# Preparing the tokens of later segments during the projections, in an encoder layer on one Trainium2 core

## The chip, the core and the metric

The kernel runs on one core of one Trainium2 chip. TensorE (PE in the profile) multiplies matrices; its weight loads are listed apart as PEld. VectorE (DVE), ScalarE (ACT) and GpSimd (POOL) work element by element, and SyncE (SP) issues transfers (DMAs). Each engine runs its own instructions in order and waits for the others on semaphores. The metric is the device time of one execution in microseconds (us). Three runs of the kernel before took 1991.27, 1995.37 and 1997.64 us: the median is 1995.37 us.

## What is computed

One transformer encoder layer in float32, over 1024 prompt tokens and 512 sample tokens of width 1024. The same 16 learned meta tokens stand ahead of both sequences.

```
h    = rmsnorm(x, norm1_g)                       # x: (tokens, 1024)
proj = h @ w_in                                  # (1024, 2304), split into qa ka va qb kb vb
qa, ka, qb, kb = rmsnorm of each 64-wide head    # times a gain per column
oa = neighbourhood attention(qa, ka, va)         # 8 heads, windows of a grid 64 wide
ob = windowed attention(qb, kb, vb)              # 8 heads over 2 shared key heads, +-128 tokens
x  = x + [rmsnorm(oa), rmsnorm(ob)] @ w_out
x  = x + (silu(h2 @ w_gate) * (h2 @ w_up)) @ w_down     # h2 = rmsnorm(x, norm2_g)
```

The change touches the first four lines and nothing else. An rmsnorm divides by the root of the mean square; for the heads that mean is itself a product, with a 128x128 matrix `head_mean` that averages over each group of 64 rows.

## The kernel before

**Precision.** A float32 product is computed as three products of a faster format (fp32r): a tensor is split into a high part (a copy in fp32r) and a low part (the tensor less its high part). `wh`, `wl` are the parts of a block of `w_in`; `hth`, `htl` those of the normed and transposed tokens. `product` (L384, L385, L386) issues high by high, low by high, high by low. One 128x512 block of the projection is thus 8 chunks of the inner dimension by 3, 24 matmuls. The head averages are an exception: one matmul of plain float32 (L2016), which the trace shows as two.

**Stages.** The 1536 tokens are three segments of 512: g = 0 and 1 are the prompt, g = 2 the sample; the 16 meta tokens ride along with segment 0. The order is: norm of segment 0, projection of 0, norm of 1, projection of 1, attention of the prompt, norm of 2, projection of 2, attention of the sample; then the output projection and the feed-forward part, which take most of the time and which the change leaves alone.

**A norm** takes a segment in tiles of 128 tokens. ACT squares and sums a tile (L1155) and takes the root (L1158); DVE inverts it (L1538) and scales the tile (L1541); PE turns it in 8 transposes (L1983); ACT copies the result out of PSUM as `hth` (L1168) and DVE takes the low part `htl` (L1554). At its end all engines meet (`phase_end`), so no product of a projection starts before its whole norm is done, and no norm of a segment before the products of the last one have let go of `hth`. Three squares of segment 1 are done ahead, during the last half steps of segment 0.

**A projection** is 18 half steps, numbered H = 0 to 17 here. H = 0 to 7 are blocks of queries; from 8 on, even ones are keys and odd ones values. In a half step
- PE does the 24 matmuls (`products`) and then, for the half step before, the head averages (L2016) or the transposes of the values (L2024, L2028) (`after`);
- ACT copies the weights of two half steps later (`wh`, L1186), copies the block out of PSUM (`raw`, L1220), squares it (`sq`, L1221), and takes the root of the averages (`rt`, L1251); in a pair of query half steps both roots come after both squares;
- POOL takes the weights' low part (`wl`, L995);
- DVE inverts the root (L1591) and multiplies block, gain and inverse into the queries `qm` (L1601); for values and keys it takes low parts (L1607, L1615), of which ACT makes the high ones (L1258, L1267).

`raw` has two buffers, so the copy L1220 of half step H waits for L1601 of half step H-2. A query half step is in step with PE when this loop over ACT and DVE closes in time.

**The end of the prompt's attention.** The last heads' outputs are scaled by POOL (L1056) with sums that go through DRAM: ACT copies them (L1315), SP stores them (L842) and spreads them over the partitions (L852). These outputs lie in `qm`, and two of the eight chunks of the sample's `htl` share their memory: `htl` waits for the scaling.

Of the kernel before, what the change touches and what calls it, by code (L numbers as in the profile page):

```python
# [12 lines left out]
P = 128  # L13
# [51 lines left out]
def hybrid_encoder_layer(nc, x_prompt, x_sample, meta_tokens, t5_table, norm1_g, w_in, qn_a_g, kn_a_g,  # L65
# [32 lines left out]
    head_mean = r("head_mean", [P, P])  # L98
    eps = r("eps", [P, 1])
# [24 lines left out]
    s = Region(qm_at[1])  # L124
# [7 lines left out]
    xt, g1 = [], []  # L132
    for g in range(NSEG):
        s = Region(qm_at[g])
        xt.append([s(f"xt{g}{i}", [P, D]) for i in range(3)])
        g1.append(s(f"g1_{g}", [P, D]))
# [14 lines left out]
    junk1 = [at("junk1p", [P, D], F32, qm_at[2] + 4 * (SEG + META) * 4), at("junk1s", [P, D], F32, tmp)]  # L151

    sq_of, rt_of = [], []
    for n, where in (("p", qm_at[2]), ("s", v_at + 4 * 1280 * 4)):
        s = Region(where)
        sq_of.append([s(f"sq_{n}{i}", [P, SEG + META]) for i in range(2)])
        rt_of.append([s(f"rt_{n}{i}", [P, SEG + META]) for i in range(2)])

# [12 lines left out]
    sq_kv = at("sq_kv", [P, SEG], F32, s.offset)  # L171
    logit = s("logit", [P, 2 * GROUP, KEYS])
# [66 lines left out]
    rt_dram = nc.dram_tensor("rt_dram", [16, 16, P], F32, kind="Internal").ap()  # L239

    with ExitStack() as ctx:
# [21 lines left out]
        g_in = sem("g_in")  # L263
        ss_done = sem("ss_done")
# [10 lines left out]
        squared = sem("squared")  # L275
        v_copied = sem("v_copied")
# [116 lines left out]
        order = ["norm0", "norm1", "norm2"]  # L393
# [4 lines left out]
        def norm_tiles(g):  # L398

            first = 0 if g == 0 else 5 + 4 * (g - 1)  # L400
            src = x_of["sample"] if g == 2 else x_of["prompt"]
            t0 = 0 if g == 2 else g * SEG
            tiles = [(first + i, P, i * P, src[t0 + i * P:t0 + (i + 1) * P, :]) for i in range(4)]
            if g == 0:
                tiles.append((first + 4, META, SEG, meta_tokens[:, :]))
            return tiles

        def pairs(eng, body):

            body(0, "q", 0)  # L410
            with eng.Fori(1, 4) as i:
                body(i, "q", i)
            body(4, "kv", 0)
            with eng.Fori(1, 4) as i:
                body(i + 4, "kv", i)
            body(8, "kvb", 0)
# [8 lines left out]
        def squares(g, kind):  # L425

            if g and kind == "kvb":
                return [sq_kv], [rt_kv]
            return sq_of[g // 2], rt_of[g // 2]

# [7 lines left out]
        def units(g, kind, slot):  # L438
# [5 lines left out]
            return [(0, SEG, bank[slot], bank[4 + slot])]  # L444

# [262 lines left out]
        def _(sp):  # L708
            def norm_first(g, tiles=(0, 1, 2), gain_at=0):

                for k in tiles:
                    m, rows, _, src = norm_tiles(g)[k]
                    sp.dma_start(xt[g][m % 3][0:rows, :], src).then_inc(x_in[m % 3], 16)
                    if k == gain_at:
                        sp.dma_start(g1[g][:, :], norm1_g.broadcast_to((P, D))).then_inc(g_in, 16)

            def norm_rest(g):
                for m, rows, _, src in norm_tiles(g)[3:]:
                    sp.wait_ge(turned, 2 * (m - 3) + 2)
                    sp.dma_start(xt[g][m % 3][0:rows, :], src).then_inc(x_in[m % 3], 16)  # L720
# [27 lines left out]
            def weight_loads(g):  # L748
                if g == 0:
                    sp.wait_ge(line_out, 16 * 7)  # L750
                for it in range(1, 9):
                    kind, i = ("q", it) if it < 4 else ("kv", it - 4) if it < 8 else ("kvb", 0)
                    if g == 0 and it == 8:
                        norm_first(1)
                    for slot in range(2):
# [4 lines left out]
                        if g == 1 and 2 * it + slot - 2 < 9:  # L760
                            lay_out_b(2 * it + slot - 2)

            with nc.allow_non_contiguous_dma("bias rows of 31 and per-head gains"):
                sp.dma_start(ident[:, :], c_ident).then_inc(ident_in, 16)
                norm_first(0)
# [14 lines left out]
                norm_rest(0)  # L780
# [89 lines left out]
            def attention_loads(seq):  # L870
# [5 lines left out]
                for h in range(first, end):  # L876
# [8 lines left out]
                    if h % 2 == 1 and h > first + 1:  # L885
                        spread_sums(h // 2 - 1)
                    if h in (18, 20):
# [4 lines left out]
                if seq == "prompt":  # L892
                    sp.wait_ge(scored, first_tile(end - 1))
                    norm_first(2, (0, 1), 2)
                store_sums(end // 2 - 1)
                if seq == "prompt":
                    sp.wait_ge(scored, first_tile(end))
                    norm_first(2, (2,), 2)
# [4 lines left out]
            norm_rest(1)  # L903
            phase_end(sp, END_OF["norm1"])
# [3 lines left out]
            sp.wait_ge(o_done, TILES["prompt"][1] // GROUP)  # L908
            first_weights(2)
            norm_rest(2)  # L910
            phase_end(sp, END_OF["norm2"])
# [76 lines left out]
        def _(pool):  # L988
            pool.memset(line_a[:, :], 0.0).then_inc(line_zero, 1)

            def project(g):
                def weight_lo(it):
                    for slot in range(2):
                        pool.wait_ge(w_hi, 18 * g + it * 2 + slot + 1)
                        pool.tensor_tensor(wl[slot][:, :, :], wraw[slot][:, :, :], f32(wh[slot][:, :, :]),  # L995
                                           ALU.subtract).then_inc(w_lo, 1)

                def body(it, kind, i):
                    if kind != "kvb":
                        weight_lo(it + 1)  # L1000

                weight_lo(0)
                phase_end(pool, END_OF[f"norm{g}"])
                pairs(pool, body)
# [66 lines left out]
            def attention(seq):  # L1071
# [33 lines left out]
                if seq == "prompt":  # L1105
                    keep_meta(first_tile(end) // GROUP - 1)
                for pair in range(end // 2 - ahead, end // 2):
# [4 lines left out]

            for g in (0, 1):
# [37 lines left out]
        def _(act):  # L1151
            def norm_root(g, m, rows):
# [1180 lines left out]
```

## Time and profile before

| | us |
|---|---|
| median of three runs | 1995.37 |
| lowest, highest | 1991.27, 1997.64 |
| span of the profiled execution | 1992.9 |
| PE busy in the span | 1868.3 (94%) |
| DVE, ACT, POOL busy | 1301.1, 996.6, 951.9 |

The profile is of one execution, and its span runs from its first to its last instruction; the start and end around it come to about 2.5 us against the median of the runs. PE is busy 94% of the span, so time can be lost or gained where PE idles, or where its work changes. The profile also gives the clock that the chip granted to TensorE (PEclk, 1 being full speed, 2.4 GHz, and one half 1.2 GHz): a busy PE at half clock gives half the work. A row of the timeline gives start, duration, engine, line, operation, the tiles written and read, the count merged into the row, and in brackets how long the engine had been idle before it and who released it.

### The profile page before, as it was taken

Reading aid. Unit: us, or ns where it says so; the run is one execution under the profiler, and the core shown is the slowest. Engines: PE = TensorE matmul, PEld = TensorE weight load, DVE = VectorE, ACT = ScalarE, POOL = GpSimd, SP = SyncE. Lnnn points to the kernel's source line nnn. Section 1 sums busy time; section 2 is a strip of 40 time slices with the busy share of each in tenths; the row PEclk is TensorE's granted clock in tenths of the full one; section 3 lists DMA queues with packets and bytes.
Section 4 is the critical chain, followed back from the end, with each engine's and each line's share of the span. In section 5 each row is a group of like instructions: output and inputs, shape, how many; then the busy total and the mean of one; then the engine's idle time right before and its main releaser. Section 6 shows DMA issues by size and latency. Waiting matters only on the chain.

```text
span 1992.9 us, 35832 instructions
## 1 busy us (share of the span) xinstructions
PE 1868.3 (94%) x12047; PEld 1678.4 (84%) x12047; DVE 1301.1 (65%) x2349; ACT 996.6 (50%) x2069; POOL 951.9 (48%) x807
## 2 busy tenths in 40 slices
PE   5995998999699997997899999999999999999998
PEld 3795777999577885887899999899999989999997
DVE  2566657888465886548666666776666676666664
ACT  3354346888435784336454443535444363544432
POOL 1331335765234652114464554646465564646553
PEclk9997998999799898998999999999999999999999
DMA  4442622444422445011332323253233325323321
GB/s 118 134 142 77 160 78 74 115 127 135 106 84 83 135 138 207 22 63 43 127 106 84 123 87 105 85 191 106 84 111 100 105 86 190 106 84 109 102 84 64
DMA packets 178796, 213.33 MB, mean 107 GB/s; under 512 B 12980, under 2 KB 157860, under 8 KB 178700
## 3 DMA queue, kind: packets, MB, share of 16 engines
q1 hardware_dynamic: 178700, 212.10, 34.2%
q8 instruction: 54, 0.88, 0.2%
q14 instruction: 42, 0.34, 0.1%
HBM read 195.76 MB, written 25.18 MB: 111 GB/s over the span
## 4 chain that ended last, share of the span: by engine, by line
PE 56%; DVE 5%; ACT 2%; issue 2%; POOL 1%; DMA 0%; ACTq 0%; POOLq 0%; DVEq 0%; SPq 0%
PE bank L384 18%; PE bank L385 18%; PE bank L386 18%; DVE mvl L1826 1%; POOL msl L1061 1%; ACT msh L1349 0%; DVE qm L1725 0%; DVE tsum L1822 0%; ACT logit L1275 0%; ACT qm L1299 0%; DVE pmeta L1676 0%; DVE logit L1661 0%; DVE ptl L1668 0%; PE bank L2092 0%; PE bank L2070 0%
## 5 line engine op out<-in xcount | busy, mean ns | idle before, releaser
L384 PE MATMUL bank<-mvh,sth 128*128 128x256 f32 x1848 | 526.7, 285 | 17.4 <-DVE act_f L1842 5.6
L385 PE MATMUL bank<-mvl,sth 128*128 128x256 f32 x1848 | 525.7, 284 | 0.0
L386 PE MATMUL bank<-mvh,stl 128*128 128x256 f32 x1848 | 525.5, 284 | 0.0
L384 PEld LDWEIGHTS bank<-mvh,sth 128*128 128x128 f32 x1848 | 357.5, 193 | 20.5 <-issue 16.7
L385 PEld LDWEIGHTS bank<-mvl,sth 128*128 128x128 f32 x1848 | 357.5, 193 | 1.2
L386 PEld LDWEIGHTS bank<-mvh,stl 128*128 128x128 f32 x1848 | 357.4, 193 | 0.0
L1131 POOL TENSOR_TENSOR dl<-draw,dh 128x1024 fp32r<-128x1024 f32 x66 | 157.9, 2415 | 369.3 <-ACT dh L1442 369.3
L1864 DVE TENSOR_TENSOR y<-bank,y 128x512 f32<-128x512 f32 x264 | 182.4, 691 | 166.9 <-PE bank L386 166.1
L995 POOL TENSOR_TENSOR wl<-wraw,wh 128x1024 fp32r<-128x1024 f32 x54 | 132.6, 2457 | 277.4 <-ACT wh L1186 277.4
L1125 POOL TENSOR_TENSOR stl<-graw,sth 128x512 fp32r<-128x512 f32 x132 | 177.2, 1343 | 102.4 <-ACT sth L1424 98.2
L384 PE MATMUL bank<-dh,acth 128*128 128x512 f32 x528 | 210.8, 399 | 7.7 <-DVE y L1864 5.3
L385 PE MATMUL bank<-dl,acth 128*128 128x512 f32 x528 | 209.6, 397 | 0.0
L386 PE MATMUL bank<-dh,actl 128*128 128x512 f32 x528 | 209.0, 396 | 0.0
L384 PE MATMUL bank<-hth,wh 128*128 128x512 f32 (+2 forms) x512 | 200.3, 391 | 4.6 <-DVEq L379 3.8
L1458 ACT ACTIVATE acth<-act_f 128x512 fp32r<-128x512 f32 x66 | 38.2, 624 | 325.3 <-PE bank L386 317.3
L386 PE MATMUL bank<-hth,wl 128*128 128x512 f32 (+2 forms) x512 | 187.2, 366 | 0.0
L385 PE MATMUL bank<-htl,wh 128*128 128x512 f32 (+2 forms) x512 | 185.9, 363 | 0.0
L1125 POOL TENSOR_TENSOR stl<-uraw,sth 128x512 fp32r<-128x512 f32 x132 | 169.3, 1307 | 4.9 <-ACT sth L1424 4.9
L1591 DVE RECIPROCAL rt_p<-rt_p 128x512 f32<-128x512 f32 (+2 forms) x30 | 84.4, 2826 | 89.4 <-ACT rt_p L1251 89.4
L1275 ACT ACTIVATE logit<-logit,negm 128x274 f32<-128x274 f32 (+1 forms) x192 | 113.8, 593 | 38.3 <-DVE negm L1661 37.3
L384 PEld LDWEIGHTS bank<-dh,acth 128*128 128x128 f32 x528 | 100.3, 190 | 31.0 <-DVE y L1864 6.3
L384 PEld LDWEIGHTS bank<-hth,wh 128*128 128x128 f32 x512 | 98.2, 192 | 30.2 <-issue 6.3
(239 smaller groups left out, 4251.8 us busy)
## 6 DMA issues: line engine op xcount, KB each, us to landing
graw<-in_w_gate SPq DMA_DIRECT2D x33, 1024.0 KB, 5.4
uraw<-in_w_up SPq DMA_DIRECT2D x33, 1024.0 KB, 5.4
draw<-in_w_down SPq DMA_DIRECT2D x66, 512.0 KB, 4.3
wraw<-in_w_in SPq DMA_DIRECT2D x54, 512.0 KB, 3.9
bias_rows<-table_a SPq DMA_DIRECT2D x36, 192.0 KB, 3.1
out<-y SPq DMA_DIRECT2D x12, 512.0 KB, 3.3
bias<-table_b SPq DMA_DIRECT2D x28, 201.0 KB, 2.6
table_a<-line_a_dram SPq DMA_DIRECT2D x8, 576.0 KB
```

Source lines behind the costliest of these rows:

```text
L384: pe.matmul(out, lhs[0], rhs[0], start=start, stop=False, skip_group_check=True)
L385: pe.matmul(out, lhs[0], rhs[1], start=False, stop=False, skip_group_check=True)
L386: return pe.matmul(out, lhs[1], rhs[0], start=False, stop=stop, skip_group_check=True)
L995: pool.tensor_tensor(wl[slot][:, :, :], wraw[slot][:, :, :], f32(wh[slot][:, :, :]), ALU.subtract).then_inc(w_lo, 1)
L1061: pool.tensor_tensor(msl[slot][:, :, :], mix_tile(i, slot), f32(msh[slot][:, :, :]), ALU.subtract).then_inc(ms_lo, 1)
L1125: pool.tensor_tensor(stl[:, i, :, :], standing(raw, i), f32(sth[:, i, :, :]), ALU.subtract).then_inc(st_lo_pool, 1)
L1131: pool.tensor_tensor(dl[j][:, :], draw[j][:, :], f32(dh[j][:, :]), ALU.subtract).then_inc(down_lo, 1)
L1275: act.activation(x, x, ACT.Exp, bias=negm[:, h % 2, t:t + 1], scale=-1.0, accum_out=lsum[:, h % 2, t:t + 1]).then_inc(expd, 1)
L1458: act.activation(acth[:, j, :], act_f[:, j, :], ACT.Copy).then_inc(act_hi, 1)
L1591: op = dve.reciprocal(rt[slot][:, u0:u0 + w], rt[slot][:, u0:u0 + w])
L1826: dve.tensor_tensor(mvl[:, i, :, :], moving(g, i), f32(mvh[:, i, :, :]), ALU.subtract).then_inc(mv_lo, 1)
L1864: dve.tensor_tensor(yt, DOWN_BANK[half][:, :], yt, ALU.add).then_inc(y_add, 1)
```

## The change

It has five parts.

1. **No norms between projections.** The phases of segments 1 and 2 and their barriers are gone. The eight tiles of later tokens (n = 0 to 3 for segment 1, 4 to 7 for segment 2) are normed and turned in the query half steps of projections 0 and 1, one in each pair of half steps: ACT squares and roots a tile in an even half step (`x_root`), DVE scales it there, behind the division of the half step before (`norm_scale`), PE turns it in the odd half step, ahead of the next products (`x_turn`), and ACT copies it out (`x_out`). Tiles are loaded into `xs` by SP (`later_x`).
2. **Where they are kept.** Segment 1's go to `qm`. Segment 2's go by way of DRAM (`ht_dram`) and come back to `qm` at the end of the prompt's attention.
3. **Splitting.** ACT and DVE make `hth` and `htl` from `qm` chunk by chunk (`split_high`, `split_low`): for segment 1 in half steps 16 and 17 of projection 0, whose last products go chunk by chunk so as to free the chunks; for segment 2 at the end of the prompt's attention, its last two chunks after the last scaling. The first weights of segment 2 are loaded in the attention, and split there by ACT and POOL.
4. **Head averages.** The squares are split too, the high part by ACT (`sqh`), the low one by POOL (`sql`), and the averages are two single-pass products with an fp32r copy of the matrix.
5. **ACT's order.** Loops are written out, and ACT does in half step H: `wh` for H+2, `raw` and `sq` of H, `sqh` of H, then the root (or value copy) of H-1, the keys of H-2, and the tile.

```diff
+            def x_turn(n):
+                g = n // 4
+                pe.wait_ge(xn_done, 5 + n + 1)
+                for b in range(2):
+                    wait(pe, staged, 2 * n - 1 + b if n % 4 else 0)
+                    for k in range(4):
+                        op = pe.transpose(turn_banks(g)[b][:, k * P:(k + 1) * P],
+                                          xs[n % 2][:, b, k * P:(k + 1) * P], ident[:, :])
+                    op.then_inc(xs_turned, 1)
...
             def project(g):            # PE
+                for H in range(18):
+                    products(g, H)
+                    if H:
+                        after(g, H - 1)
+                    elif g == 1:
+                        after(0, 17)
+                    n = prepared(g, H)             # 4 * g + H // 2 for g < 2 and H < 8
+                    if n is not None and H % 2:
+                        x_turn(n)
...
             def after(g, H):
-                            op = pe.matmul(mb[:, 0:w], head_mean[:, :], sq[slot][:, u0:u0 + w],
-                                           start=True, stop=True)
+                        pe.matmul(mb[:, 0:w], head_mean_r[:, :], sqh[slot][:, u0:u0 + w],
+                                  start=True, stop=False, skip_group_check=True)
+                        op = pe.matmul(mb[:, 0:w], head_mean_r[:, :], sql[slot][:, u0:u0 + w],
+                                       start=False, stop=True, skip_group_check=True)
...
             def project(g):            # DVE
+                    if H:
+                        finish(g, H - 1)           # divide, or value_low
...
+                    if g == 0 and H == 16:
+                        for k in range(KT):
+                            split_low(1, k)
+                    n = prepared(g, H)
+                    if n is not None and H % 2 == 0:
+                        norm_scale(5 + n, P, xs[n % 2], g1s)
...
             def project(g):            # POOL
+                for H in range(18):
+                    if H < 16 or g == 0:
+                        weight_lo(18 * g + H + 2)
+                    if is_normed(H):
+                        pool.wait_ge(squared_hi, normed_of(g, H))
+                        pool.tensor_tensor(sql[slot][:, 0:w], squares(g, kind)[0][slot][:, 0:w],
+                                           f32(sqh[slot][:, 0:w]), ALU.subtract).then_inc(squared_lo, 1)
...
             def project(g):            # ACT
+                    take_out(g, H)                 # wh of H+2, raw, sq, sqh of H
+                    if H:
+                        finish(g, H - 1)           # root, or value_high
+                    if H >= 2 and half_step(H - 2)[0] != "q" and slot == 0:
+                        key_high(g, H - 2)
+                    elif g == 1 and H == 0:
+                        key_high(0, 16)
+                    if n is not None:
+                        x_out(n) if H % 2 else x_root(n)
...
             def sample_low(k):         # DVE, at the end of the prompt's attention
+                if k == 3:
+                    dve.wait_ge(o_done, TILES["prompt"][1] // GROUP)
+                if k == 6:
+                    dve.wait_ge(o_scaled, 8)
+                split_low(2, k)
...
             norm()
-            for g in (0, 1):
-                norm(g)
-                project(g)
+            project(0)
+            project(1)
             attention("prompt")
-            norm(2)
             project(2)
```

DVE in the query half steps, before: the body of the loop over a pair (`rt` buffers _101 and _102), between its branches.

```order
L1591 RECIPROCAL rt_p_101<-rt_p_101 128x512
L1601 ISA
L1601 SCALAR_TENSOR_TENSOR qm<-raw_92,gains,rt_p_101 128x512
L1589 REGISTER_ALU
L1591 RECIPROCAL rt_p_102<-rt_p_102 128x512
L1601 ISA
L1601 SCALAR_TENSOR_TENSOR qm<-raw_93,gains,rt_p_102 128x512
```

DVE at the same place after (`rt` is _92 and _93; L1731 is the inversion, L1740 the product, L1690 and L1692 `norm_scale`; `spare` holds the tile):

```order
L1731 RECIPROCAL rt_p_93<-rt_p_93 128x512
L1740 SCALAR_TENSOR_TENSOR qm<-raw_86,gains,rt_p_93 128x512
L1690 RECIPROCAL rms<-rms 128x1
L1692 SCALAR_TENSOR_TENSOR spare<-spare,rms 128x2x512
L1731 RECIPROCAL rt_p_92<-rt_p_92 128x512
L1740 SCALAR_TENSOR_TENSOR qm<-raw_85,gains,rt_p_92 128x512
```

The scaling of a tile stands behind the division of the odd half step before it, in every pair of query half steps of segments 0 and 1 but the first of segment 0, where nothing is ahead of it.

PE at the end of the second block of queries, before (buffers _86 and _87 of `wh`):

```order
L384 MATMUL bank<-hth,wh_87 128x512
L385 MATMUL bank<-htl,wh_87 128x512
L386 MATMUL bank<-hth,wl_91 128x512
L2016 MATMUL bank<-sq_p_99,head_mean 128x512
L2040 UNCONDITIONAL_BRANCH
L2040 ISA
L384 MATMUL bank<-hth,wh_86 128x512
```

PE at the same place after (`product` is L403 to L405, the averages L2228 and L2230, `x_turn` L2184):

```order
L403 MATMUL bank<-hth,wh_80 128x512
L404 MATMUL bank<-htl,wh_80 128x512
L405 MATMUL bank<-hth,wl_84 128x512
L2228 MATMUL bank<-sqh_p_94,head_mean_r 128x512
L2230 MATMUL bank<-sql_p_96,head_mean_r 128x512
L2184 MATMUL bank<-ident,spare 128x128 x8
L403 MATMUL bank<-hth,wh_79 128x512
L404 MATMUL bank<-htl,wh_79 128x512
```

The eight transposes of a tile now stand ahead of the next block's products, so these wait when the tile does.

ACT in the query half steps, before: a pair in the loop.

```order
L1186 ACTIVATE wh_86<-wraw_88 128x1024
L368 ISA
L1220 ACTIVATE raw_92<-bank 128x512
L1221 ACTIVATE sq_p_99<-bank 128x512
L1186 ACTIVATE wh_87<-wraw_89 128x1024
L1220 ACTIVATE raw_93<-bank 128x512
L1221 ACTIVATE sq_p_100<-bank 128x512
L1247 REGISTER_ALU
L1251 ACTIVATE rt_p_101<-bank,eps 128x512
L1247 REGISTER_ALU
L1251 ACTIVATE rt_p_102<-bank,eps 128x512
```

ACT after, an even half step and the start of the odd one behind it (L1255 `wh`, L1286 `raw`, L1287 `sq`, L1291 `sqh`, L1324 the root, L1227 and L1229 `x_root`, L1365 `x_out`):

```order
L1255 ACTIVATE wh_79<-wraw_81 128x1024
L1286 ACTIVATE raw_85<-bank 128x512
L1287 ACTIVATE sq_p_90<-bank 128x512
L1291 ACTIVATE sqh_p_94<-sq_p_90 128x512
L1324 ACTIVATE rt_p_93<-bank,eps 128x512
L1227 ACTIVATE spare,ssq<-spare 128x2x512
L1229 ACTIVATE rms<-ssq,eps 128x1
L1255 ACTIVATE wh_80<-wraw_82 128x1024
L1286 ACTIVATE raw_86<-bank 128x512
L1287 ACTIVATE sq_p_91<-bank 128x512
L1291 ACTIVATE sqh_p_95<-sq_p_91 128x512
L1324 ACTIVATE rt_p_92<-bank,eps 128x512
```

The root of the half step before (`rt_p_93` in the even one) is behind this half step's `wh`, `raw`, `sq` and `sqh`.

## Rows read from the trace of the kernel before

**Rows 1.** The page: one group of instructions (busy us, mean ns of one).
```profile
L1458 ACT ACTIVATE acth<-act_f 128x512 fp32r<-128x512 f32 x66 | 38.2, 624 | 325.3 <-PE bank L386 317.3
```

**Rows 2.** Windows: stretch, length, busy PE PEld DVE ACT POOL, clock, DMA share, GB/s.
```profile
202.00:306.00 104.00, 103.07 (x439) 78.81 (x437) 61.70 (x42) 46.97 (x74) 38.05 (x16) 1.00 0.43 113
...
51.50:55.00 3.50, 3.50 (x10) 2.68 (x10) 3.00 (x1) 0.40 (x1) 1.77 (x1) 0.51 0.64 181
...
187.50:191.50 4.00, 3.95 (x9) 3.14 (x10) 0.00 (x0) 0.00 (x0) 0.00 (x0) 0.51 0.60 162
```

**Rows 3.** Timeline of one query half step of segment 1 (start, us, engine, line).
```profile
206.95 1.02 PE L2016 MATMUL bank<-sq_p,head_mean 128*128 128x512 f32 x2
...
208.01 0.69 ACT L1251 ACTIVATE rt_p<-bank,eps 128x512 f32<-128x512 f32 x1 [4.60 <-PE bank L2016]
...
208.60 1.05 ACT L1186 ACTIVATE wh<-wraw 128x1024 fp32r<-128x1024 f32 x1
...
208.73 3.35 DVE L1591 RECIPROCAL rt_p<-rt_p 128x512 f32<-128x512 f32 x1 [1.07 <-ACT rt_p L1251]
...
209.54 0.59 ACT L1220 ACTIVATE raw<-bank 128x512 f32<-128x512 f32 x1
...
209.72 2.41 POOL L995 TENSOR_TENSOR wl<-wraw,wh 128x1024 fp32r<-128x1024 f32 x1 [5.36 <-ACT wh L1186]
...
210.02 0.60 ACT L1221 ACTIVATE sq_p<-bank 128x512 f32<-128x512 f32 x1
...
212.12 0.75 DVE L1601 SCALAR_TENSOR_TENSOR qm<-raw,gains,rt_p 128x512 f32<-128x512 f32 x1
...
213.35 1.02 PE L2016 MATMUL bank<-sq_p,head_mean 128*128 128x512 f32 x2
```

**Rows 4.** Timeline of ACT: the same copy in two pairs of keys and values.
```profile
263.56 0.58 ACT L1220 ACTIVATE raw<-bank 128x512 f32<-128x512 f32 x1
...
276.55 0.58 ACT L1220 ACTIVATE raw<-bank 128x512 f32<-128x512 f32 x1
```

**Rows 5.** Timeline between the projections of segments 0 and 1.
```profile
162.39 1.16 PE L2016 MATMUL bank<-sq_p,head_mean 128*128 128x256 f32 x4 [2.53 <-ACT sq_p L1221]
...
164.65 1.91 PE L1983 MATMUL bank<-ident,xt 128*128 128x128 f32 x16
...
172.38 4.99 DVE L1615 TENSOR_TENSOR kall<-rt_p,kall 64x512 fp32r<-64x512 f32 x4 [2.72 <-ACT kmeta L1267]
...
182.77 1.28 DVE L1541 SCALAR_TENSOR_TENSOR xt<-xt,rms,g 128x1024 f32<-128x1024 f32 x1
...
185.90 0.69 DVE L1554 TENSOR_TENSOR htl<-bank,hth 128x512 fp32r<-128x512 f32 x1 [0.64 <-ACT hth L1168]
...
187.55 0.80 PE L384 MATMUL bank<-hth,wh 128*128 128x512 f32 x1 [1.47 <-DVEq L379]
```

**Rows 6.** Timeline after the attention of the prompt.
```profile
503.53 0.33 SPq L842 DMA_DIRECT2D rt_dram<-rt_sb  x1
...
513.02 2.94 POOL L1056 TENSOR_TENSOR qm<-qm,rinv_q 128x512 f32<-128x512 f32 x2 [12.72 <-DMA rinv_q<-rt_dram]
...
526.16 0.79 PE L384 MATMUL bank<-hth,wh 128*128 128x512 f32 x1 [1.46 <-DVEq L379]
```

**Rows 7.** Timeline: POOL beside DVE, in a key half step and in norm 2.
```profile
130.22 2.66 POOL L995 TENSOR_TENSOR wl<-wraw,wh 128x1024 fp32r<-128x1024 f32 x1 [8.35 <-ACT wh L1186]
...
130.63 2.45 DVE L1615 TENSOR_TENSOR kmeta<-rt_p,kmeta 64x16 f32 x2
...
515.92 2.36 POOL L995 TENSOR_TENSOR wl<-wraw,wh 128x1024 fp32r<-128x1024 f32 x1
...
517.49 1.87 DVE L1541 SCALAR_TENSOR_TENSOR xt<-xt,rms,g 128x1024 f32<-128x1024 f32 x1
```

**Rows 8.** Timeline of PE and POOL at the first head averages of segment 0.
```profile
48.57 4.70 POOL L995 TENSOR_TENSOR wl<-wraw,wh 128x1024 fp32r<-128x1024 f32 x2 [27.81 <-ACT wh L1186]
...
49.45 1.12 PE L2016 MATMUL bank<-sq_p,head_mean 128*128 128x512 f32 x2 [2.44 <-ACT sq_p L1221]
```

More of the change, by code:

```diff
@@ L392, in hybrid_encoder_layer, with norm_tiles, halves, later_source @@
         END_OF = {}
-        order = ["norm0", "norm1", "norm2"]
+        order = ["norm0"]
         for i, name in enumerate(order):
             END_OF[name] = i + 1
[L398 to L405, printed above, removed]
-            return tiles
[L408 to L416, printed above, removed]
+        def norm_tiles():
+            tiles = [(i, P, i * P, x_of["prompt"][i * P:(i + 1) * P, :]) for i in range(4)]
+            tiles.append((4, META, SEG, meta_tokens[:, :]))
+            return tiles
+        def halves(wide):
+            return wide.rearrange("p (a b) -> p a b", a=2)
+        def later_source(n):
+            if n < 4:
+                return halves(x_of["prompt"][SEG + n * P:SEG + (n + 1) * P, :])
+            return halves(x_of["sample"][(n - 4) * P:(n - 3) * P, :])
+        def half_step(H):
+            it, slot = divmod(H, 2)
+            return (("q", it) if it < 4 else ("kv", it - 4) if it < 8 else ("kvb", 0)) + (slot,)
+        def is_normed(H):
+            kind, _, slot = half_step(H)
+            return kind == "q" or slot == 0
+        def prepared(g, H):
+            return 4 * g + H // 2 if g < 2 and H < 8 else None
+        def turn_banks(g):
+            return (bank[6], bank[7]) if g == 0 else (bank[2], bank[3])
         def columns(kind, slot, i):
@@ new lines, in finish, with x_root, x_out @@
+            def finish(g, H):
+                if is_normed(H):
+                    root(g, H)
+                else:
+                    value_high(g, H)
+            def x_root(n):
+                act.wait_ge(xs_in[n % 2], 16 * (n // 2 + 1))
+                norm_root(5 + n, P, xs[n % 2])
+            def x_out(n):
+                g, j = divmod(n, 4)
+                for b in range(2):
+                    act.wait_ge(xs_turned, 2 * n + b + 1)
+                    if g and j >= 2:
+                        act.wait_ge(ht_out, 32 * (j - 1))
+                    dst = qm[:, 1, 4 * b:4 * b + 4, j * P:(j + 1) * P]
+                    if g:
+                        dst = turned_x[j % 2][:, b, :].rearrange("p (k c) -> p k c", c=P)
+                    act.activation(dst, turn_banks(g)[b][:, :].rearrange("p (k c) -> p k c", c=P), ACT.Copy
+                                   ).then_inc(staged, 1)
@@ L1576, in project, with finish @@
+            def finish(g, H):
+                if is_normed(H):
+                    divide(g, H)
+                else:
+                    value_low(g, H)
             def project(g):
-                def body(it, kind, i):
-                    if g and kind == "kvb":
+                for H in range(18):
+                    if g and H == 17:
                         dve.wait_ge(k_lo, 5 * g + 4)
@@ L1618, in project @@
-                pairs(dve, body)
+                    if H:
+                        finish(g, H - 1)
+                    elif g == 1:
+                        value_low(0, 17)
+                    if H >= 2 and half_step(H - 2)[0] != "q" and H % 2 == 0:
+                        key_low(g, H - 2)
+                    elif g == 1 and H == 0:
+                        key_low(0, 16)
+                    if g == 0 and H == 16:
+                        for k in range(KT):
+                            split_low(1, k)
```

563 lines of the change are left out of this document (328 added, 235 removed).

## The prediction, made before the changed kernel was run

> **What bounds the kernel now.** I read the windows first, to see whether PE leaves anything over. Inside a projection it does not: between 202 and 306 us it is busy 103.07 of 104 us at full clock [rows 2]. The timeline shows why: in a query half step one head average follows the other after 213.35 - 206.95 = 6.40 us [rows 3]. The window's 439 matmuls make 0.235 us each, the averages' and transposes among them; for the 24 products of a block I take 0.231 each, 5.54, which leaves 0.86 of the half step to the averages' two passes. The other engines have slack in this half step, but not much: `raw`, `sq`, root, inversion and L1601 are one chain, and PE goes on because it waits for none of it.
>
> Next come the places where PE does wait. Between projections 0 and 1 its last block ends at 162.39 - 2.53 = 159.86 and the next product starts at 187.55 [rows 5], with only an average and some transposes between. After the attention of the prompt the products start at 526.16 [rows 6], though the attention's last work for PE is over before 504. And these pauses cost twice: after each, the granted clock is 0.51, as from 187.5 to 191.5 us, or from 51.5 to 55.0 after a pause of only 2.44 us [rows 2, 8]. That second pause matters most here, for it shows what a pause of a few us inside a projection does.
>
> **What goes.** (a) From the end of segment 0's last block to the end of segment 1's second: 187.55 + 2 x 5.54 + 1.9 (half of the 4 us at half clock are lost) = 200.5, less 159.86, is 40.7 us. After, two blocks and the value transposes (0.9) remain, 12.0 us, and the split of eight chunks. PE frees a chunk every 0.7 us while it does the last block, and `split_low` takes 0.69 each [rows 5], 5.5 in all; but DVE comes to them only after the value and key parts of half steps 14 and 15. I allow 5 us, so 17: -23.7, between -29 (no wait) and -19 (10 us).
>
> (b) Before, segment 2's second block ends at 526.16 + 11.1 + 1.9 = 539.1. After, the products of six chunks can run early; the last two wait for the scaling of the last heads. That began 9.5 us after its sums were stored, behind the loads of tiles and weights, and took 2.94 us, to 515.96 [rows 6]. With less ahead of it I take 514.5 for its end, then 0.62 + 2 x 0.69 for the split, 6 products and a block: 514.5 + 2.0 + 6.9 = 523.4, less some 1 us because chunk 6 goes first: 522.5, so -16.6 (-13 if the transfers land no earlier and the clock is down, -19 at best).
>
> (c) A pair of keys and values takes 276.55 - 263.56 = 12.99 us [rows 4], as PE waits for root and transposes. In the new order its own work is the bound: 2 x 5.54 + 0.46 + 5 transposes of 0.12 (16 take 1.91 [rows 5]) = 12.1. I take -0.8 for each of 12 pairs: -9.6, between 0 and -11.
>
> **What comes.** (d) The averages fall to 2 x 0.23 = 0.46, but a chain takes their place. `raw` of H+1 waits for L1601 of H-1, whose root is now behind `raw`, `sq` and `sqh` of H: 0.48 (issue of `raw`, 209.54 to 210.02) + 0.60 + 0.62 [rows 1] + 0.69 + 0.10 + 3.35 + 0.16 + 0.75 = 6.75 [rows 3] against 6.40. Segment 2's eight pay 0.3 each: +2.5, between -3 (PE bound at 6.0) and +4.
>
> (e) The first average of segment 0 waits for `sqh` and then for `sql` on POOL, which has a `wl` ahead of it, from 48.57 for about 2.4 us [rows 8]; `sql` is half as wide, so some 1.2 us: 48.57 + 2.35 + 1.2 = 52.1 in place of 49.45: +2.7 (0 to +3).
>
> (f) The tiles. `norm_scale` is issued in even half steps, behind the division of the half step before, and PE turns the tile ahead of the products of the next even one. From the end of the block of the even H: `wh` 0.94, then the chain of (d), 6.75: 7.7. The tile: 0.16 + 1.28 [rows 5] and hops, 9.2. PE gets to its turn after an average, a block and an average: 0.46 + 5.54 + 0.46 = 6.5. So it stands for 2.7 us, in every pair. Then 8 transposes, 0.96, and a block: a pair takes 13.0 + 2.7 = 15.7, where two half steps took 12.8. That holds if DVE has the memory to itself. It doesn't: `wl` of H+3 is ready to start at 6.0 + 0.94 + 0.08 = 7.0, runs 2.41 us [rows 3], and so lies across the tile's scaling at 7.9. What that costs the trace shows [rows 7]: two subtractions of 64x16 took 2.45 us beside a `wl`, and a scaling that takes 1.28 alone took 1.87 because the `wl` from 515.92 still had 0.8 to run. Here L1601 holds `wl` back to 7.7, `wl` then holds the scaling to 10.1, and the tile is ready at 11.4: PE stands 4.8 us and the pair takes 17.8, +5.0. Bounds are +2.9 (never held) and +5.5.
>
> The Trainium skill has this as a rule ("SBUF — State Buffer", section "Who interferes with whom"): a DVE instruction with two inputs in SBUF and a GpSimd instruction that reads SBUF contend for one shared port pair, and the later one is blocked for the whole of the other. The trace agrees, with 2.45 us beside the `wl` of 2.66. By that rule the pair is 17.8; without it, 15.7.
>
> Tile 0 is not late: nothing is ahead of it on DVE, and PE waits in (e) anyway. Tiles 1, 2, 3 of segment 0 and 5, 6, 7 in segment 1 are: 6 x 5.0 = +30. Tile 4 is scaled behind the values and keys of segment 0 (L1615 alone 4.99 us for four, ACT's copies ahead of them [rows 5]): 0.94 + 1.7 + 0.6 + about 3.4 + 3.4 + 1.5 = 11.5 or so, and a `wl`: a stall of 5 to 8 us; I take +8 for this pair, 5 to 11.
>
> (g) The clock. Each of these seven stalls is longer than the 2.44 us of rows 8, after which 3.5 us ran at 0.51 and 1.7 us were lost. After 187.5 it was 4 us and 1.9. So at least 1.6 each; if a stall brings two such stretches, 3.8. I take the middle, 2.7: +19 (11 to 27).
>
> (h) The end of projection 1, where keys come one place later: +0.5. Loads for the tiles and the way of segment 2 through DRAM (2 MB out and back) lie beside work; the covers are a projection of over 100 us and the attention, and without them (b) is at its worse bound.
>
> **The sum:** -23.7 - 16.6 - 9.6 + 2.5 + 2.7 + 30 + 8 + 19 + 0.5 = +12.8. On the profiled span of 1992.9 that is 2005.7; the runs' median is 2.5 above the span, so **2008 us**.
>
> **Rivals.**
> *Not held, so faster.* If the tile's scaling mostly gets its ports ahead of `wl` (a slower `wh`, or an L1601 that ends just after `wl` is due), stalls are 2.7: 6 x 2.9 + 6 + 7 x 1.6 = 34.6 in place of 57: -10, 1985. For it: the two meet within a us. Against: `wl` has been waiting for the ports when L1601 ends. Chance 0.15.
> *Held, but the clock costs little, so no change.* Clock 5 in place of 19: -1, 1994. For it: POOL's and DVE's stalls may split PE's pauses. Against: rows 8. Chance 0.19.
> *Neither:* 17.4 + 6 + 2 in place of 57: -19, 1976. Chance 0.08.
> *Worse.* The clock drops twice for each stall (27), and segment 0's split waits 10 us for DVE: +13 on top of the forecast, 2021. For it: the 4 us at half clock after 187.5 follow a pause of just 1.47 us [rows 2, 5], behind earlier ones. Against: 13 us of work lie between two stalls.
> *The tiles are not late at all,* if DVE's division of H-1 were done while PE works on H: that is the change doing what it says. It is shut out by the order, which puts that root behind `sqh` of H; I count it with *Neither*.
>
> **How the numbers follow.** The forecast has 0.43. Slower by over 0.3% (6 us, about what a measurement of this kernel can tell) is the forecast and *Worse*: 0.58. Within 0.3% is *no change*: 0.19. Faster is *Not held* and *Neither*: 0.23. The range runs from 1984, which takes in *Not held*, to 2024, beyond *Worse*; it leaves out *Neither* and the tails. The forecast's own range, by the bounds of (a), (f) and (g), is 1998 to 2018.
>
> **What the profile after would show.** Right: no gap of more than some 6 us at the two transitions; PE idle before `x_turn` (L2184), released by DVE's L1692, for some 4 to 5 us, seven times, the one at the start of segment 1 longer; pairs of query half steps 17 to 20 us apart in segments 0 and 1, and 13 to 13.5 in segment 2; L1692 at some 3 us mean beside its 1.28; half clock in short stretches between 60 and 110 us, and again in segment 1. Wrong: L1692 at 1.3 us and pairs under 16 us would put the fault in (f); full clock through the stalls, in (g); a gap of 10 us or more before segment 1's first block, in (a).

## The result, and the profile after

The changed kernel took 2006.89 us, median of four runs (2003.28 to 2007.92), against 1993.9 us for the kernel before (the three runs above and a fourth of 1992.44) on the same chip: a ratio of 1.0062, with a 95% interval of 1.0047 to 1.0077. It is slower by 12 to 13 us. The forecast was 2008 us. The profiled execution has a span of 2005.7 us, which is the forecast of the sum to the tenth; how much of that is luck is told below.

I read the stalls first. This is one pair of query half steps of segment 0 in the changed kernel, DVE, ACT, POOL and PE in one timeline each (start, us, engine, line); L1692 is the tile's scaling, L2184 its transposes, L2228 the head averages; `...` marks rows left out.

```profile
68.53 0.40 PE L2228 MATMUL bank<-sqh_p,head_mean_r 128*128 128x512 f32 x1
...
66.02 3.35 DVE L1731 RECIPROCAL rt_p<-rt_p 128x512 f32<-128x512 f32 x1 [5.83 <-ACT rt_p L1324]
69.41 0.75 DVE L1740 SCALAR_TENSOR_TENSOR qm<-raw,gains,rt_p 128x512 f32<-128x512 f32 x1
70.07 0.15 DVE L1690 RECIPROCAL rms<-rms 128x1 f32<-128x1 f32 x1
70.27 3.18 DVE L1692 SCALAR_TENSOR_TENSOR spare<-spare,rms 128x1024 f32<-128x1024 f32 x1
...
68.73 1.06 ACT L1255 ACTIVATE wh<-wraw 128x1024 fp32r<-128x1024 f32 x1 [1.38 <-PE bank L405]
...
69.86 2.51 POOL L1057 TENSOR_TENSOR wl<-wraw,wh 128x1024 fp32r<-128x1024 f32 x1 [2.33 <-ACT wh L1255]
...
73.50 1.97 PE L2184 MATMUL bank<-ident,spare 128*128 128x128 f32 x8 [4.34 <-DVE spare L1692]
75.13 0.78 PE L403 MATMUL bank<-hth,wh 128*128 128x512 f32 x1
...
88.14 0.40 PE L2228 MATMUL bank<-sqh_p,head_mean_r 128*128 128x512 f32 x1
```

The `wl` starts at 69.86, 0.07 us after its `wh` is done and 0.30 before L1740 ends; the scaling is next on DVE at 70.27, 0.41 us later. Alone it takes 1.28 us [rows 5]; here it takes 3.18, until 1.08 us after the `wl` has ended at 72.37. PE has stood for 4.34 us by then, and the averages two half steps on start 88.14 - 68.53 = 19.61 us after these, where two half steps took 12.8 before [rows 3]. Then the clock, in three windows of the same trace (columns as in [rows 2]): the first is what follows this stall, the second what follows that, the third segment 2's query half steps, where no tile is prepared.

```profile
73.50:77.80 4.30, 4.30 (x14) 3.76 (x15) 3.96 (x2) 1.19 (x2) 1.08 (x1) 0.50 0.83 260
77.80:82.10 4.30, 4.30 (x19) 3.47 (x18) 0.00 (x0) 0.00 (x0) 0.00 (x0) 0.98 0.31 120
...
555.20:596.00 40.80, 37.43 (x157) 28.91 (x156) 24.16 (x11) 22.11 (x32) 22.19 (x13) 1.00 0.29 85
```

14 instructions, eight of them short transposes, at a granted clock of 0.50, against 19 products at 0.98 in the same 4.3 us: that is the half clock. The other places of the forecast: the first average of segment 0, the first two pieces of segment 1's first block, tile 4, and segment 2's first block.

```profile
53.63 0.79 PE L2228 MATMUL bank<-sqh_p,head_mean_r 128*128 128x512 f32 x1 [6.88 <-POOL sql_p L1069]
...
184.66 0.47 PE L403 MATMUL bank<-hth,wh 128*128 128x512 f32 x1 [1.89 <-DVE htl L1765]
190.38 0.51 PE L403 MATMUL bank<-hth,wh 128*128 128x512 f32 x1 [1.31 <-DVE htl L1765]
...
210.30 1.97 PE L2184 MATMUL bank<-ident,spare 128*128 128x128 f32 x8 [9.77 <-DVE spare L1692]
...
541.07 0.77 PE L403 MATMUL bank<-hth,wh 128*128 128x512 f32 x1 [3.33 <-DVE htl L1765]
```

The long gaps ahead of 187.55 and 526.16 [rows 5, 6] are gone, as the change says: 1.89, 1.31 and 3.33 us are left of them. What came in their place are 6.88 (2.44 before [rows 8]), 9.77 and six times 4.3 us.

### The profile page after: what moved, and what is told of

The parts are those of the page before. It is cut to its first block, busy times and chain, and to the rows that moved or that the text cites. A ratio compares the mean times of both kernels' runs of the same rounds, so it can differ in the third digit from the quotient of the medians.

```text
span 2005.7 us, 35413 instructions
## 1 busy us (share of the span) xinstructions
PE 1861.0 (93%) x12047; PEld 1683.6 (84%) x12047; DVE 1315.3 (66%) x2350; ACT 1030.8 (51%) x2124; POOL 1007.8 (50%) x846
## 4 chain that ended last, share of the span: by engine, by line
PE 55%; DVE 5%; ACT 2%; issue 2%; POOL 1%; DMA 0%; ACTq 0%; POOLq 0%; DVEq 0%; SPq 0%
PE bank L403 18%; PE bank L404 18%; PE bank L405 18%; DVE mvl L2016 1%; POOL msl L1127 1%; ACT msh L1501 0%; DVE qm L1913 0%; DVE tsum L2012 0%; ACT logit L1407 0%; ACT qm L1431 0%; DVE pmeta L1853 0%; DVE ptl L1845 0%; PE bank L2304 0%; DVE logit L1838 0%; DMA draw<-in_w_down 0%
## 5 line engine op out<-in xcount | busy, mean ns | idle before, releaser
L403 PE MATMUL bank<-mvh,sth 128*128 128x256 f32 x1848 | 527.4, 285 | 16.5 <-DVE act_f L2032 5.6
L405 PE MATMUL bank<-mvh,stl 128*128 128x256 f32 x1848 | 526.3, 285 | 0.0
L403 PEld LDWEIGHTS bank<-mvh,sth 128*128 128x128 f32 x1848 | 357.4, 193 | 19.6 <-issue 16.0
L405 PEld LDWEIGHTS bank<-mvh,stl 128*128 128x128 f32 x1848 | 357.6, 193 | 0.0
L403 PE MATMUL bank<-dh,acth 128*128 128x512 f32 x528 | 209.1, 396 | 7.7 <-DVE y L2054 5.3
L405 PE MATMUL bank<-dh,actl 128*128 128x512 f32 x528 | 207.6, 393 | 0.0
L403 PE MATMUL bank<-hth,wh 128*128 128x512 f32 (+2 forms) x512 | 193.9, 379 | 7.5 <-DVE htl L1765 6.5
L405 PE MATMUL bank<-hth,wl 128*128 128x512 f32 (+2 forms) x512 | 190.3, 372 | 0.0
L404 PE MATMUL bank<-htl,wh 128*128 128x512 f32 (+2 forms) x512 | 190.2, 372 | 0.0
L1731 DVE RECIPROCAL rt_p<-rt_p 128x512 f32<-128x512 f32 (+2 forms) x30 | 84.3, 2823 | 82.0 <-ACT rt_p L1324 82.0
L1255 ACT ACTIVATE wh<-wraw 128x1024 fp32r<-128x1024 f32 x54 | 57.0, 1058 | 149.3 <-PE bank L405 124.7
L403 PEld LDWEIGHTS bank<-dh,acth 128*128 128x128 f32 x528 | 99.4, 188 | 30.6 <-DVE y L2054 6.4
```

The lines of the kernel that those rows point to most:

```text
L403: pe.matmul(out, lhs[0], rhs[0], start=start, stop=False, skip_group_check=True)
L404: pe.matmul(out, lhs[0], rhs[1], start=False, stop=False, skip_group_check=True)
L405: return pe.matmul(out, lhs[1], rhs[0], start=False, stop=stop, skip_group_check=True)
L1255: act.activation(wh[G % 2][:, :, :], wraw[G % 2][:, :, :], ACT.Copy).then_inc(w_hi, 1)
L1731: op = dve.reciprocal(rt[:, u0:u0 + w], rt[:, u0:u0 + w])
```

## The experiments

Each is an edit of the changed kernel; every ratio is to the kernel before, timed on the same chip. The edits are shortened, their comments are mine, and `...` marks what is left out. Differences between two changed kernels are of their medians; the kernel before read 1993.9 with the result and 1991.75 to 1992.51 with the experiments, so by the ratios they come out up to some 2 us smaller. "Pair" is the time between the head averages of every second query half step, read from PE's timeline.

**1. PE turns the tile one half step later.**

```diff
-                    if n is not None and H % 2:
-                        x_turn(n)
+                    if g < 2 and H in (2, 4, 6, 8):
+                        x_turn(4 * g + H // 2 - 1)      # ACT's x_out likewise
```

> The tiles' transposes (and their copies out) come one half step later: PE turns tile n behind the products of the next even half step, DVE and POOL are left as they are. Theory A (PE stands because it reaches the tile 4.3 us before the scaling that is queued behind a division, and pays the half clock on top): the stalls of 4.3 us go, pairs fall from about 20 to 14.6 us (the scaling still lies between two divisions on DVE), the 9.8 us stall of tile 4 shrinks, 1965 to 1972 us. Theory B (the loss is the split squares and ScalarE's order, the stall only shows it elsewhere): the wait moves to the head averages, 2000 us or more.

1975.19 us, ratio 0.9911 (0.9881 to 0.9941): faster than before, 32 us better than the change, if 3 us above the expected range. No tile but one is waited for any more (1.18 us); pairs are 12.9 to 17.8 us. Theory A stands for the bulk. A remainder of the wait did move to the head averages, as theory B had it for the whole: PE waits 2.05 to 2.37 us for `sql` ahead of the averages in three query half steps, which makes the long pairs.

**2. POOL's `wl` waits for the scaling.**

```diff
+                    if n is not None and H % 2:
+                        pool.wait_ge(xn_done, 5 + n + 1)
                     if H < 16 or g == 0:
                         weight_lo(18 * g + H + 2)
```

> POOL waits for the tile's scaling before it starts the wl of the odd half step, so the two do not meet. Theory A: the scaling takes 1.28 us instead of 3.19, PE's six stalls fall from 4.33 to 2.4 us, worth 11 us, and up to 10 more if the clock then drops for less: 1986 to 1996 us. Rival (3.19 is not the meeting with wl but the tile's own, strided reading): the scaling stays at 3.19 and the time at 2007, or above it since wl starts later.

1989.51 us, ratio 0.9985 (0.9972 to 0.9998). In the trace of this kernel the scaling is back at its own time, and PE waits 1.9 us less:

```profile
L1695 DVE SCALAR_TENSOR_TENSOR spare<-spare,rms x8: 1283/1286/1477, 53.8 to 250.5; 128x1024 f32<-128x1024 f32 x8
...
89.33 1.97 PE L2187 MATMUL bank<-ident,spare 128*128 128x128 f32 x8 [2.43 <-DVE spare L1695]
```

The meeting with `wl` costs 17 us of the whole (15 by the ratios): 11 in the six stalls themselves, 3 in tile 4's, which falls from 9.77 to 6.68. The pair is 17.0 us in segment 0 and 17.2 in segment 1. After 2.43 us of idle time the transposes of segment 0 still run at half clock (1.97 us). In segment 1, after the same pause, they run at full clock and the half comes a microsecond later:

```profile
217.50 1.09 PE L2187 MATMUL bank<-ident,spare 128*128 128x128 f32 x8 [2.45 <-DVE spare L1695]
...
219.00:222.00 3.00, 3.00 (x8) 2.32 (x7) 2.96 (x2) 0.38 (x1) 2.15 (x2) 0.50 0.23 69
```

**3. PE is kept busy while it waits.**

```diff
+                if n % 4:
+                    pe.wait_ge(staged, 2 * n)
+                    for k in range(36):
+                        pe.transpose(turn_banks(g)[0][:, (k % 4) * P:(k % 4 + 1) * P], ident[:, :], ident[:, :])
                 pe.wait_ge(xn_done, 5 + n + 1)
                 for b in range(2):
-                    wait(pe, staged, 2 * n - 1 + b if n % 4 else 0)
```

> 36 extra transposes of the identity (0.12 us each, 4.3 us) fill PE's stall ahead of tiles 1, 2, 3, 5, 6 and 7; nothing else changes, and they are overwritten. If idle time is what lowers the granted clock, it stays at 1.00 there and each of six pairs gives back 2.4 us: 1993 us, pairs at 17.6. If the clock falls for another reason, the extra work only fills the gap, or adds to it: 2007 us or more.

1993.26 us, ratio 1.0004 (0.9992 to 1.0017): the same as before, 13.6 us better than the change, though the scaling is as late as ever. PE's timeline shows the filling, and the transposes behind it at full clock:

```profile
85.46 4.09 PE L2183 MATMUL bank<-ident 128*128 128x128 f32 x36
90.00 1.09 PE L2187 MATMUL bank<-ident,spare 128*128 128x128 f32 x8 [0.45 <-DVE spare L1692]
```

Pairs are 17.5 to 17.8 us instead of 19.6 to 20.5. So the half clock behind each stall costs 2.1 to 2.8 us (pair against the same pair), and it is the idling that brings it.

**4. Float32 head averages as before, all the rest as changed.**

```diff
-                    act.activation(squares_split(g, kind)[0][slot][:, 0:w], sq[slot][:, 0:w], ACT.Copy
-                                   ).then_inc(squared_hi, 1)          # and POOL's sql, and the two products
+                        op = pe.matmul(mb[:, 0:w], head_mean[:, :], sq[slot][:, u0:u0 + w],
+                                       start=True, stop=True)
```

> The head averages as before (one float32 matmul of the unsplit squares), all the rest as changed. The chain from block to division loses sqh (0.6 us), PE pays 0.4 us more per average. Theory A: six pairs gain 0.6, the first average of segment 0 some 4 us, segment 2's queries 2, the key pairs lose 0.4 each: 1999 to 2003 us, and PE's stalls ahead of the tiles fall only to about 2.9 us. Theory B (the split squares are the loss): 1994 us or less.

1973.37 us, ratio 0.9897 (0.9866 to 0.9927). I had expected 1999 to 2003; by its time this was theory B's kernel. Without the rest of the profile one would say that the split squares' work is the loss. The timelines of DVE, POOL and PE show something else:

```profile
68.45 0.75 DVE L1728 SCALAR_TENSOR_TENSOR qm<-raw,gains,rt_p 128x512 f32<-128x512 f32 x1
...
69.12 0.16 DVE L1678 RECIPROCAL rms<-rms 128x1 f32<-128x1 f32 x1
69.31 1.29 DVE L1680 SCALAR_TENSOR_TENSOR spare<-spare,rms 128x1024 f32<-128x1024 f32 x1
...
69.97 2.89 POOL L1057 TENSOR_TENSOR wl<-wraw,wh 128x1024 fp32r<-128x1024 f32 x1 [3.96 <-ACT wh L1248]
...
70.66 1.09 PE L2172 MATMUL bank<-ident,spare 128*128 128x128 f32 x8 [1.00 <-DVE spare L1680]
```

Now the scaling starts 0.66 us ahead of the `wl`, which is the one to wait (2.89 us instead of 2.4). The tile is 1.9 us earlier by that, 0.7 by the missing `sqh`, and PE comes 0.8 us later because float32 averages are longer: 4.34 becomes 1.00. The clock stays at 1.00 from 62 to 107 us and the pair is 14.9:

```profile
62.20:107.30 45.10, 42.10 (x206) 32.93 (x205) 28.71 (x18) 22.63 (x39) 16.02 (x6) 1.00 0.39 122
```

So theory A2, for the next runs: the split costs little by its work and much by its place, because 0.66 us decide who has the memory first.

**5. The split kept, `sqh` behind the root.**

```diff
-                    finish(g, H - 1)                   # root of H-1, behind sqh of H
+                    if H and is_normed(H - 1):
+                        finish(g, H - 1)
+                        square_high(g, H)              # sqh
...
```

> The squares stay split in two, but ScalarE makes the high part (sqh) behind the root of the half step before instead of ahead of it. So no work goes, only 0.66 us leave the chain from a block to the tile. Theory A2 (the 0.66 us that sqh puts ahead of the root make L1740 end 0.6 us after wl is due instead of before it, so the tile's scaling loses its turn at the memory to wl, 1.9 us, and the longer stall brings the half clock): scaling at 1.28 us, stalls 1.5 to 2 us, clock mostly full, pairs of 14.4 to 15, segment 2's queries 6.0 to 6.2 instead of 6.75: 1968 to 1977 us. Rival (the work of the split itself, on POOL and ScalarE, is the loss): 2000 us or more.

1978.37 us, ratio 0.9929 (0.9913 to 0.9946), 28.5 us better than the change with all of its work still done, if 1.4 us beyond the expected range. The scaling comes ahead of a `wl`, which is the one to pay:

```profile
86.23 1.28 DVE L1702 SCALAR_TENSOR_TENSOR spare<-spare,rms 128x1024 f32<-128x1024 f32 x1
...
86.51 3.27 POOL L1057 TENSOR_TENSOR wl<-wraw,wh 128x1024 fp32r<-128x1024 f32 x1 [2.35 <-ACT wh L1255]
...
87.57 1.09 PE L2194 MATMUL bank<-ident,spare 128*128 128x128 f32 x8 [1.76 <-DVE spare L1702]
```

Pairs are 14.9, with the clock at 1.00 from 62 to 109 us. Experiment 2 is the comparison, with `sqh` left where it was: there too the scaling is ahead of the `wl`, but the stall is 2.43 instead of 1.76 us, the half clock follows, and the kernel takes 11 us more. So the order at the memory is not the whole of the loss. One part of the expectation failed: segment 2's query half steps came to 6.2 to 7.7, 7.0 in the mean, not 6.0 to 6.2. With `sqh` later, `sql` is later too, and PE waits for it there.

**6. The delay without the split.** Kernel 4 with two idle copies by ScalarE ahead of the root, in segments 0 and 1.

```diff
+                    if kind == "q" and g < 2:
...
+                        for e in range(2):
+                            act.activation(squares_split(g, kind)[0][slot][:, 0:SEG], sq[slot][:, 0:SEG], ACT.Copy
+                                           ).then_inc(squared_hi, 1)
...
```

> Float32 head averages of the unsplit squares, with nothing for POOL or PE to do for a split; but ScalarE copies the squares twice into a buffer that nobody reads, ahead of the root, in the query half steps of segments 0 and 1: about 1.4 us more in the chain that the tile's scaling ends. Theory A2 (the chain's length decides who has the memory first): the scaling is due 0.7 us after wl starts instead of 0.7 us before, takes 2.9 to 3.2 us, PE stalls 4 us or more with the half clock behind, pairs go from 14.9 to about 20: 2000 to 2008 us. Rival (what the split costs is POOL's and PE's part of it): the scaling stays at 1.28, a pair pays the 1.4 us at most, 1973 to 1983 us.

2007.38 us, ratio 1.0069 (1.0052 to 1.0086): 1.4 us of delay per half step cost 34 us, with none of POOL's or PE's part of the split. The trace corrects one detail. The scaling itself took 1.28 us; it was the division's product ahead of it on DVE that met the `wl` here:

```profile
92.48 2.93 DVE L1734 SCALAR_TENSOR_TENSOR qm<-raw,gains,rt_p 128x512 f32<-128x512 f32 x1
95.33 0.15 DVE L1684 RECIPROCAL rms<-rms 128x1 f32<-128x1 f32 x1
95.51 1.28 DVE L1686 SCALAR_TENSOR_TENSOR spare<-spare,rms 128x1024 f32<-128x1024 f32 x1
...
92.52 2.34 POOL L1057 TENSOR_TENSOR wl<-wraw,wh 128x1024 fp32r<-128x1024 f32 x1 [3.98 <-ACT wh L1248]
...
96.86 1.97 PE L2178 MATMUL bank<-ident,spare 128*128 128x128 f32 x8 [4.64 <-DVE spare L1686]
```

0.75 us became 2.93, and the stall is the sum of its parts: 1.00 + 1.4 + 2.2 = 4.6. The product is recorded 0.04 us ahead of the `wl` and yet was the one held: where starts lie this close, the durations tell who had the memory. The delay here is twice that of `sqh`; that 0.66 us are enough is shown from the other side, by experiments 4 and 5.

**7. Scaling ahead of the division**, with the tile's root at the end of the odd half step before.

```diff
+                    n = prepared(g, H)                 # DVE
+                    if n is not None and H % 2 == 0:
...
+                        norm_scale(5 + n, P, xs[n % 2], g1s)
                     if H:
                         finish(g, H - 1)               # it stood ahead of norm_scale
```

> The squares stay split and the order of sqh as changed; a tile's root goes to the end of the odd half step before, and DVE scales it ahead of the division that it stood behind. PE's order is as changed. Theory A (PE waits for the scaling's place in DVE's order): no stall ahead of any tile, full clock, pairs of 13.0 to 13.6, tile 4 no longer behind the keys of segment 0: 1959 to 1967 us. Rival (the tiles' work is too much for the chain of DVE and ScalarE wherever it stands): pairs of 15 or more, 1975 us or more.

1975.62 us, ratio 0.992 (0.9903 to 0.9938). PE waits 0.6 us in all for scaled tiles, as theory A has it, but the time is 9 us beyond its range, and the rival has its point: pairs are 12.9 to 13.5 us, but 16.1 and 17.6 at the end of segment 0, where the division's product in turn meets a `wl` (2.17 and 2.91 us in the trace), and 15 to 21 at the start of segment 1 (2.85 us; PE waits up to 5.18 us for `sql` there). The chain is too long for PE with `sqh` in it, as the next run bears out.

**8 to 10. Both remedies.** Kernel 7 with float32 averages; the same with the split kept in the key half steps alone; and kernel 1 with float32 averages.

> Both: the tile is scaled ahead of the division, and the head averages are one float32 matmul of the unsplit squares. PE is then the bound in the query half steps: pairs of 2 x 6.40 + 0.96 = 13.8 in segments 0 and 1, segment 2 at 6.40; key pairs 0.4 longer than with the split. 1956 to 1964 us, within 4 us of scaling first alone.

> As the one before, with the squares split and the two single-pass products in the key half steps alone, where no root waits behind sqh. Key pairs fall from 12.84 to 12.4: 4 us less than with float32 averages throughout, 1952 to 1960 us.

> Float32 head averages, and PE turns each tile one half step later. The chain is short and PE is late enough: pairs of 13.8, PE bound, no stall ahead of a tile but tile 4's (8.3 us with float32 averages, some 2 to 3 here): 1957 to 1964 us, the same as scaling first with float32 averages. If DVE's order is what matters and not where PE meets the tile, it stays near 1973.

1960.26 us (ratio 0.9831, 0.98 to 0.9862), 1959.36 us (0.9834, 0.9817 to 0.985) and 1958.14 us (0.9836, 0.9819 to 0.9852). All three lie in their ranges; they cannot be told apart, and each beats both kernels, the one before by 1.6 to 1.7%. Two details of the expectations failed. Kernel 8 was to come within 4 us of kernel 7, and is 15 us faster: the pairs fall from up to 21 us to 13.7 to 16.2. And the 4 us that the split was to save in the key pairs don't show in the times of kernel 9, though most key pairs did fall by 0.4 us. The division's product is still held now and then in kernels 8 and 10 (1.26 and 1.29 us in the mean instead of 0.75), but PE no longer stands for it. In the last of them PE has no gap at all from 59 to 115 us:

```profile
59.00:115.00 56.00, 56.00 (x319) 47.09 (x318) 37.17 (x24) 29.02 (x54) 19.37 (x8) 1.00 0.45 139
```

## Why the prediction was right

Its terms against the two traces:

| term | forecast | measured | how read |
|---|---|---|---|
| (a) between segments 0 and 1 | -23.7 | -24.3 | 40.7 to 16.4 us |
| (b) end of attention to segment 2's second block | -16.6 | -17.7 | 34.9 to 17.2 |
| (c) keys and values | -9.6 | -7.9 | half steps 8 to 17: -3.9, -3.9, 0.0, less the half clock in the first |
| (d) segment 2's queries | +2.5 | +2.4 | half steps 2 to 7 |
| (e) first average, with tile 0 | +2.7 | +5.2 | start of half step 2 |
| (f), (g) six tiles, and the half clock of all seven | +49 | +43.5 | half steps 2 to 7, and the half clock in 8 |
| (f) tile 4 | +8 | +13.5 | end of half step 1 to start of 2 |
| (h) and the rest of the program | +0.5 | -1.9 | the sum less the others |

The likeliest case came about: the scaling held by `wl` (3.19 us median, forecast 3.5 from 7.9 to 11.4), the stall (4.34, forecast 4.8), the half clock behind it (2.1 to 2.8, forecast 2.7), pairs of 19.6 to 20.5 (forecast 17.8 and 2.7 of half clock, 20.5). Experiments 2 and 3 undo the meeting and the half clock one at a time: 17 and 13.6 us. One step was not as written: L1740 hardly holds the `wl` back, which starts as soon as its `wh` is done and takes 2.51 us, but the `wl` then holds the scaling, as (f) says.

What was off is small term by term, and cancels. (e) left out tile 0's own transposes (1.6 us at half clock) and `wh`'s later landing (48.80 instead of 47.37). (c) took -0.8 for all twelve pairs from one pair of segment 1; a pair of segment 2 took 12.40 before, not 12.99, so there is less to gain, and its first key pair loses that again, as it waits for the longer chain. The six tiles came out cheaper than forecast, tile 4 dearer: its stall is 9.77 us, not 5 to 8. Part of that is again a meeting with a `wl`, which (f) allowed for without a figure: four small subtractions ahead of the scaling, 3.81 us in the changed kernel, but 0.72 in experiment 7 (the third line below), where no `wl` was running.

```profile
204.61 2.50 POOL L1057 TENSOR_TENSOR wl<-wraw,wh 128x1024 fp32r<-128x1024 f32 x1 [5.17 <-ACT wh L1255]
...
204.92 3.81 DVE L1759 TENSOR_TENSOR kmeta<-rt_p,kmeta 64x16 fp32r<-64x16 f32 x4
...
191.44 0.72 DVE L1765 TENSOR_TENSOR kmeta<-rt_p,kmeta 64x16 fp32r<-64x16 f32 x4
```

The table's last row hides a cost and a gain. From the last product of segment 1 to PE's last work of the prompt's attention the changed kernel took 202.5 us instead of 199.1; (h) had 0.5 of these 3.4. Of the whole, 2.9 lie in the first 60 us, part of them at a lower granted clock (0.91 against 1.00 in the third 20 us), 0.5 in the rest; why is open. Against it stands chance: from the first product of the feed-forward part's second matrix to PE's last instruction, code that is the same in all twelve kernels, PE took 1005.9 us in the profile of before, 1001.6 in that of after, and between 1001.6 and 1007.4 in the others. The same pause of 2.64 us shows where it comes from, first in the kernel before, then in the changed one, each with the window behind it:

```profile
1270.74 0.80 PE L384 MATMUL bank<-dh,acth 128*128 128x512 f32 x1 [2.64 <-DVE y L1864]
...
1271.00:1278.00 7.00, 7.00 (x19) 5.48 (x20) 3.84 (x5) 0.00 (x0) 0.22 (x1) 0.58 0.50 150
```

```profile
1287.87 0.50 PE L403 MATMUL bank<-dh,acth 128*128 128x512 f32 x1 [2.64 <-DVE y L2054]
...
1288.00:1295.00 7.00, 7.00 (x31) 5.59 (x32) 5.91 (x8) 0.00 (x0) 0.35 (x1) 1.00 0.49 152
```

19 instructions in one, 31 in the other. A sum that meets the span to the tenth has met it by luck: 4.3 us of chance in the feed-forward part, and misses of up to 5.5 us in single terms that cancel.

Where the prediction was right for the time and too short in its reason is the split of the squares. It priced that part at +2.5 and +2.7, by (d) and (e). Undone alone it gives back 33.5 us (experiment 4), and moved behind the root 28.5 (experiment 5), because `sqh`, which stands as one 0.62 in the chain of (d) and (f), is what brings the scaling under the `wl`. The rival *Not held* spoke of two events "within a us" of each other; it should have asked which part of the change puts them in that order. Then the loss would have been written down to the order of ScalarE, where most of it belongs, and not to the tiles' place on DVE alone. Both readings have their share: the tiles' place makes a stall of 1.0 to 1.8 us (experiments 4 and 5). The 0.66 us make it 2.4 by their own length, which is enough for the half clock (experiment 2), and 4.3 with the 1.9 that the scaling waits under the `wl`.

The split's own work is not shown to cost anything by itself beyond (d) and (e); nor was it run alone in the kernel before, so what it would do there is open.

## What to carry to other kernels

When work is moved under a busy engine, write down when it is due on each queue and when it can be ready, to the tenth of a microsecond; if it is late, turn it one step later rather than make the engine wait, for PE paid the stalls of 2.4 us and more here twice, once in idle time and once at half clock. Look at what the two engines that share the memory do within a microsecond of each other there: a copy of 0.6 us ahead of the root cost 28 us, some 17 of them because it changed who came first and the rest because a stall 0.7 us longer brought the half clock. And when undoing one part gives back more than the whole change lost, read in the trace whether it was that part's work or only its delay.

## What the runs showed of the hardware

- The granted clock after the same pause is not always the same: behind 2.43 to 2.45 us in experiment 2 it was half at once in segment 0, and full for a microsecond before it was half in segment 1; behind 2.64 us in the feed-forward part it was half in one profile and full in another. Behind stalls of 1.0 and 1.76 us (experiments 4 and 5) it stayed at 1.00.
- Transposes of the identity that nobody reads keep the clock up: 36 in 4.09 us, then eight in 1.09 instead of 1.97.
- An instruction of DVE with two inputs in memory that meets a running `wl` is held until that ends: 1.28 us became 3.18, ending 1.08 us after the `wl`; 0.75 became 2.93, ending 0.55 us after it. And `wl` in its turn went from 2.4 to 2.89 and 3.27 when it came second.
